# Modulation groups in one stretch instead of two halves, in the head of a macaron decoder step

**Trace summary.** One profiled execution on the slowest core, in us unless ns is written; L12 is line 12 of the kernel. 1 busy time (PEld: TensorE's weight loads), 2 busy tenths in 40 slices (PEclk: granted clock), 3 DMA queues, 4 the chain that ended last, 5 costly groups with the idle time before them and its releaser, 6 DMA issues.

```text
span 2378.6 us, 45946 instructions
## 1 busy us (share of the span) xinstructions
PE 2361.0 (99%) x17450; PEld 2275.5 (96%) x17450; DVE 1209.3 (51%) x2096; ACT 838.1 (35%) x1133; POOL 149.4 (6%) x173
## 2 busy tenths in 40 slices
PE   9999999999999999999999999999999999999998
PEld 7888999999999999999999999999999999999998
DVE  4665434434533545457677747454454454456444
ACT  3332223222222332235576634232332333333334
POOL 3000000000000000021131211000000000000003
PEclk9999999999999999999999999999999999999999
DMA  9999998988998857854544464454555555554553
GB/s 336 357 332 346 286 276 267 260 272 265 273 282 267 257 164 226 261 160 130 170 144 123 133 185 125 138 161 140 155 151 143 147 159 141 144 162 147 147 152 106
DMA packets 680257, 481.05 MB, mean 202 GB/s; under 512 B 15349, under 2 KB 603785, under 8 KB 679801
## 3 DMA queue, kind: packets, MB, share of 16 engines
q1 hardware_dynamic: 678080, 473.10, 66.6%
q0 software_dynamic: 1776, 6.26, 0.8%
q10 hardware_dynamic: 306, 0.40, 0.1%
HBM read 476.53 MB, written 5.13 MB: 203 GB/s over the span
## 4 chain that ended last, share of the span: by engine, by line
PE 94%; DVE 2%; ACT 1%; issue 1%; DMA 0%; DVEq 0%; ACTq 0%
PE ps L605 29%; PE ps L607 29%; PE ps L606 29%; PE ps L616 5%; PE ps L591 1%; DMA raw<-in_ffn_w_up 0%; ACT hi L1100 0%; DVE h_lo L1538 0%; DVE work L1525 0%; PE ps L994 0%; DVE lo L1489 0%; DVE work L1554 0%; DVE h_lo L1534 0%; PE ps L930 0%; DVE work L2007 0%
## 5 line engine op out<-in xcount | busy, mean ns | idle before, releaser
L605 PE MATMUL ps<-h_hi,hi 128*128 128x320 f32 x3456 | 1076.5, 311 | 4.2 <-DVE lo L1489 2.0
L607 PE MATMUL ps<-h_hi,lo 128*128 128x320 f32 x3456 | 1068.4, 309 | 0.0
L606 PE MATMUL ps<-h_lo,hi 128*128 128x320 f32 x3456 | 1068.4, 309 | 0.0
L1489 DVE TENSOR_TENSOR lo<-raw,hi 128x1024 fp32r<-128x1024 f32 (+1 forms) x608 | 731.5, 1221 | 479.2 <-ACT hi L1100 478.5
L1100 ACT ACTIVATE hi<-raw 128x1024 fp32r<-128x1024 f32 (+1 forms) x608 | 624.5, 1049 | 991.4 <-PE ps L607 857.9
L605 PEld LDWEIGHTS ps<-h_hi,hi 128*128 128x128 f32 x3456 | 649.3, 188 | 19.3 <-issue 15.2
L606 PEld LDWEIGHTS ps<-h_lo,hi 128*128 128x128 f32 x3456 | 649.5, 188 | 0.3
L607 PEld LDWEIGHTS ps<-h_hi,lo 128*128 128x128 f32 x3456 | 649.4, 188 | 0.0
L605 PE MATMUL ps<-a_hi,hi 128*128 128x320 f32 x1376 | 426.5, 310 | 0.0
L607 PE MATMUL ps<-a_hi,lo 128*128 128x320 f32 x1376 | 425.2, 309 | 0.0
L606 PE MATMUL ps<-a_lo,hi 128*128 128x320 f32 x1376 | 425.1, 309 | 0.0
(11 more groups left out here) (233 smaller groups left out, 917.7 us busy)
## 6 DMA issues: line engine op xcount, KB each, us to landing
raw<-in_ffn_w_gate SPq DMA_DIRECT2D x172, 512.0 KB, 4.2
raw<-in_ffn_w_up SPq DMA_DIRECT2D x172, 512.0 KB, 5.1
raw<-in_ffn_w_down SPq DMA_DIRECT2D x160, 512.0 KB, 4.7
mod_raw<-in_ada_w SPq DMA_DIRECT2D x144, 512.0 KB, 8.1
work<-in_ada_w SPq DMA_DIRECT2D x144, 512.0 KB, 8.1
raw<-in_w_in SPq DMA_DIRECT2D x56, 512.0 KB, 3.7
raw<-in_w_out SPq DMA_DIRECT2D x32, 512.0 KB, 3.9
raw<-in_ffn_w_down SPq DMA_DIRECT2D x16, 384.0 KB, 2.8
```

Of the source, the lines that this page charges most:

```text
L605: mm(out, w_hi, r_hi, start=first, stop=False)
L606: mm(out, w_hi, r_lo, start=False, stop=False)
L607: return mm(out, w_lo, r_hi, start=False, stop=last)
L1489: v.tensor_tensor(lo_slot(u)[:, 0:n], raw_slot(u)[:, 0:n], hi_slot(u)[:, 0:n], ALU.subtract).then_inc(lo_done, 1)
```

**Timings so far.**

| what | value |
|---|---|
| median of three runs | 2378.34 us (2377.16 to 2378.95) |
| profiled execution, span | 2378.6 us |
| TensorE busy, share of span | 2361.0 us, 99% |
| VectorE, ScalarE, GpSimd busy | 1209.3, 838.1, 149.4 us |
| DMA over the whole span | 481.05 MB, 202 GB/s |
| DMA from 60 to 220 us (the quarters) | 55.15 MB, 345 GB/s |
| chain that ended last | TensorE 94% |
| granted TensorE clock, mean | 0.996 of full speed |

**Reference program.**

```python
def _layer(x, c, ...):
    mod = (silu(c) @ ada_w + ada_b).reshape(B, 9, 1, 2048)      # ada_w: 2048 x 18432, float32
    sh1, sc1, gt1, sh2, sc2, gt2, sh3, sc3, gt3 = [mod[:, i] for i in range(9)]
    h = rmsnorm(x, g1) * (1 + sc1) + sh1
    x = x + 0.5 * gt1 * ((silu(h @ f1g) * (h @ f1u)) @ f1d)     # 2048 -> 5504 -> 2048
    h = rmsnorm(x, g2) * (1 + sc2) + sh2
    ...                                                         # mixer: RG-LRU and attention
    h = rmsnorm(x, g3) * (1 + sc3) + sh3
    x = x + 0.5 * gt3 * ((silu(h @ f2g) * (h @ f2u)) @ f2d)
```

**Patch.** In the quarters all eight parts of a group are multiplied in one stretch in front of units 2 and 6 (the first group of the first quarter keeps its two halves, after unit 0 and in front of unit 2); in the down stage in front of the middle unit of a group's run. The loads are put in the same order: eight parts, then four weight units, instead of four parts and two units.

```diff
@@ SyncE: order of the loads
             for q in range(QUARTERS):
                 u = 8 * q + 8
-                for i, (group, first) in enumerate(((3, 0), (3, 4), (4, 0), (4, 4))):
-                    head_group(2 * q + group, range(first, first + 4))
-                    head_unit(u + 2 * i)
-                    head_unit(u + 2 * i + 1)
-            for i, (group, first) in enumerate(((11, 0), (11, 4), (12, 0), (12, 4))):
-                head_group(group, range(first, first + 4))
-                head_unit(40 + 2 * i)
-                head_unit(40 + 2 * i + 1)
+                for i in range(2):
+                    head_group(2 * q + 3 + i, range(MODS))
+                    for n in range(4):
+                        head_unit(u + 4 * i + n)
+            for i in range(2):
+                head_group(11 + i, range(MODS))
+                for n in range(4):
+                    head_unit(40 + 4 * i + n)
             head_group(13, range(MODS))
@@ TensorE: the quarters
                 for i in range(8):
-                    if i % 2 == 0 and (q or i):
-                        for n in range(4):
-                            mod_unit(i % 4 * 2 + n, first if i < 4 else second)
+                    if i % 4 == 2:
+                        for n in range(4 if q == 0 and i == 2 else 0, MODS):
+                            mod_unit(n, first if i < 4 else second)
                     quarter_unit(q, i)
@@ TensorE: the down stage behind them
                     for n in range(8):
                         group = groups[n // per]
-                        if n % (per // 2) == 0:
-                            for part in range(4):
-                                mod_unit(n % per // (per // 2) * 4 + part, group)
+                        if n % per == per // 2:
+                            for part in range(MODS):
+                                mod_unit(part, group)
                         arrive(u + n, None)
```

**Outcome.** The kernel needs nearly the same time, 0.24% more.

The changed kernel took 2383.92 us (median of nine runs, 2381.29 to 2387.15) beside 2377.19 us of the kernel before (nine runs on the same chip, 2376.09 to 2378.95): 6.7 us more, a ratio of 1.0024 with a 95% interval from 1.0016 to 1.0032. Timed a second time, on the chip of the last experiment, it took 2383.45 us beside 2378.39 us (1.0022, from 1.0013 to 1.0032). The change made the kernel slower by 5 to 7 us, about 0.2%.

A forecast was written before the change was run, and what follows sets the result against it. The prediction took TensorE to bound the kernel where the change acts; -3.2 us for merging, +5.1 for the boundaries and +0.9 at the down stage gave +2.8 us, so 2381 us, from 2377.5 to 2384.5.

The forecast's parts named there:

- The way: Sign of the whole change: the kernel gets slower, by +2.8 us.
- the main mechanism: Between quarters, the moved half no longer hides the making of the next h, so TensorE waits: 5.1 us.
- Merging saves 0.32 us per group, 3.2 us in all: Quarters and down stage: one TensorE re-entry saved in each of ten merged groups, 3.2 us off the path.
- Each boundary loses its cover, 1.7 us, 5.1 us in all: Three quarter boundaries: without the half, TensorE waits some 1.7 us for the next quarter's h at each, 5.1 us.
- The down stage starts 0.9 us later: Start of the down stage: six of eight blocks cover 2.7 us of the wait for a_lo, leaving about 0.9 us.
- The loads should not bind: A group and four units are 12 loads, 6.3 MB in about 18 us, 350 GB/s beside 345 before; no cost.
- the strongest way to a clear loss: Eight-load bursts delay weights or group 13, half a microsecond in each of eight cycles, more behind the down stage: about 2387 us.
- The sum: Merging, boundaries and down stage together: -3.2 + 5.1 + 0.9 = +2.8 us.

The follow-up runs named there:

- the last experiment: Eight idle matmuls of ones put in front of unit 0 of the second, third and fourth quarter of the changed kernel: 2383.35 us beside 2383.45 us.

**Why the prediction was right, and where it was too low.**

The forecast was 2381 us, +2.8, with a range up to 2384.5; measured were 2383.9, +6.7, and the second time +5.1. The way and the main mechanism were right and the size was too small. That the time lies within the range is in part luck: the range was set around the kernel before at 2378.3 us, which ran at 2377.2 beside the changed one, and as a difference the range ended at +6.2, below the first comparison's +6.7 and above the second's +5.1. The forecast gave 0.75 to a change within 0.2% and 0.21 to a larger loss; the measured 0.24 and 0.22% fall just beyond, on the side of the loss.

The main cause of the loss: the half stretch between the last unit of a quarter and the first unit of the next was not a cost, because TensorE would have had to wait there for the next quarter's normalized input. With the half moved away, TensorE idles at all three boundaries, 1.7 us each, 5.0 us in the trace, waiting for the first `h_lo`, the low part of that input. Putting the half back at these three places alone brought the kernel to 2379.1 us beside 2378.5 of the kernel before. Putting eight idle matmuls there (1.8 us) left the changed kernel where it was, at 2383.35 beside 2383.45 us. Both follow from a wait. That it is a wait for `h_lo`, and not for a load, the traces show: the first matmul starts 0.14 us after the first `h_lo` ends (160.79 and 160.93 us), and with the idle matmuls in the gap 0.15 us after it (122.91 and 123.06 us).

Point by point:

- **"Merging saves 0.32 us per group, 3.2 us in all."** Right. Segments that hold one merge and nothing else became 0.33 to 0.34 us shorter (18.42 to 18.09 us). With halves put back at the boundaries and in front of the down stage, group 12 multiplied two units earlier and six groups still merged, the trace was 1.75 us shorter from the first transpose of a group in the quarters to the end and the median 2.7 us lower (0.9990, from 0.9981 to 0.9999). What is saved is one way into and out of the column-tiled stretch: the Trainium skill, "TensorEngine Tiling (Array Packing)", Key Properties, says that a change of the tiling mode drains TensorE. It gives no time for it; the traces agree that a stretch less saves time, 0.33 us, but no run here separates the drain from what else differs between the two kinds of matmul.
- **"Each boundary loses its cover, 1.7 us, 5.1 us in all."** The wait was as forecast (1.69, 1.67 and 1.68 us in the trace), but the term was too small: a boundary became 1.71 to 1.75 us longer although one merge in it saves 0.33, so it lost 2.04 to 2.08 us, 6.2 us in all. The forecast took the idle time for the whole loss. But the idle time ends where the first matmul starts, and in the chain this matmul then adds 0.39 us, where one in the stream adds 0.15 (0.16 us of the difference is only that matmuls are shown with 0.31 us and overlap). The first of the next block of the contraction adds 0.22 instead of 0.15, and the first of the next unit 0.35, where it added 0.28 before. Together that is 0.38 us at each boundary, 1.1 us in all. It is not a price of standing idle: with the idle matmuls in the gap the boundary took as long (20.27 us). Said more simply, the four parts that were moved had cost nothing at the boundary and cost 1.73 us in their new place (a stretch of eight takes 3.59 us, one of four 1.86).
- **"The down stage starts 0.9 us later."** Right: the wait for `a_lo` was 0.7 us, and net of its merge that segment lost 0.65 + 0.33 = 1.0 us.
- **"The loads should not bind."** Right in the quarters, wrong behind them. In the quarters the change's load order alone, on the kernel before, cost nothing clear of the noise (2378.97 beside 2378.53 us). But the forecast looked only at the quarters' sum of bytes. Behind the down stage, group 13's eight parts could all be loaded only when group 12 had been used, in front of the fifth of eight units (248.8 us), and the next chunk's weights stand behind them in the same queue. Their first unit went out at 256.56 and landed 12.2 us later, and TensorE, through with group 13 at 270.4, waited until 273.1. Before, half of group 13 was already loaded from 237.7 us on, the first weight unit went out at 252.84, and ScalarE had it 7.7 us later, at 260.5. The forecast had named this, bursts of eight loads that make weights come late in the quarters and behind the down stage, as the strongest way to a clear loss (2387 us), but put it at nothing in its sum. It happened behind the down stage only.
- **The sum.** Booked between the turns, the trace gives -3.3 for ten merges, +6.2 for the boundaries, +1.0 at the down stage, +2.7 for the late weights and +0.5 in the first quarter: with -0.1 in the rest 7.0 us, where +6.9 were found. The late weights and the first quarter are terms that the forecast's sum did not have. The 0.5 us in the first quarter are lost cover too: the half in front of unit 4 is gone there, and TensorE waits for VectorE to empty a PSUM bank, 0.4 us in this trace and 0 to 1.3 us in five others with that half moved. The kernel before and the one with the load order alone have no such wait.

What stays open is the average cost of the late weights. In four executions with this part of the change the wait was 2.6, 1.0, 0.9 and 0 us: the unit lands at about the time at which it is needed. With group 12 two units earlier ScalarE had it 4.6 us ahead of the turn of group 12 (2.3 us behind it in the changed kernel) and the wait was gone from the trace, but that kernel's median stood 5.1 us over the kernel before, as the changed kernel's did when it was timed again, so no difference of the medians shows it. The wait in the first quarter, which varies as well, was 0.9 us longer in that trace than in the first one of the changed kernel.

**What to carry to other kernels.**

Before work is moved on the engine that sets the end, look at what becomes ready during it: a stretch that stands between a producer's chain and its first user costs only what it exceeds that chain by (here 2.05 us of work, of which nothing was paid: without the half a boundary took 20.26 us, 1.73 of them for the four parts that had moved into the next stretch, which leaves 18.53 beside the 18.55 of before). Read it from the end time of the last producer instruction beside the start of the first consumer; here 0.3 us of room lay between them, in a kernel whose page says 99% busy. To test whether a gap is a wait or a cost, fill it with idle work: if the time stays, it is a wait.

**What the runs showed that was not expected.**

- A wait shown with 1.7 us cost 2.04 to 2.08 us from turn to turn. The first matmul behind it adds 0.39 us to the chain instead of 0.15, of which 0.16 us is the shown overlap, and two more matmuls come 0.07 us later each. With idle matmuls in the gap no wait is shown, and the boundary took as long.
- Behind eight loads of 512 KB the first weight unit landed 12.2 us after its issue, where before, behind four, it took 7.7, though SyncE had issued nothing for 7 us before the eight (242.5 to 249.5 us). In the 20 us from 249 us on, the DMA engines moved 286 GB/s in the changed kernel, beside 345 in the quarters of the kernel before.
- The profiled executions reached the first turn of the quarters at 59.9 to 63.3 us, the changed kernel in its two executions at 59.9 and 63.1. So two spans of single executions differ by up to 3.4 us from the start-up alone, half of the effect that was sought; booking from a common mark inside the kernel took it out.
